# Retention block on eight cores: the opening of the kernel reordered, with separate semaphores for identity and vectors and finer norm batches

## The edit

Identity and vectors each get a semaphore: TensorE's first wait is for the identity alone, and the work on the vectors (`constant_columns`, and SiLU of `c`) stands behind the first tile's reads. The norm batches become three, one, three and one tiles. In the first half, blocks 0 and 1 of `x` are multiplied by the inverse norms first (`normal_x`), and scale and shift are applied by ScalarE (high part) and VectorE (whole value into a scratch tile, then the low part). The first block of the second half is made, rounded and differenced in two pieces of 256 columns. TensorE's sums for block 1 stand behind the first two key products, and the fills and turns around them are placed anew. The declarations of semaphores are left out below.

```diff
             squares_dve = mod1_rows[:, KT // 2:, :].rearrange("p k c -> p (k c)")
+            h_scratch = mod1_rows[:, 2:4, :].rearrange("p k c -> p (k c)")
             keys_stage = sb("keys_stage", [P, 4, UNIT], into=a)
...
         NORM_BANKS = [3, 6]
-        NORM_BATCHES = [(0, 4), (4, 2), (6, 2)]
+        NORM_BATCHES = [(0, 3), (3, 1), (4, 3), (7, 1)]
         FILL_BANK = 2
...
-            act.dma_start(ident[:, :], eye).then_inc(consts_in, 16)
-            act.dma_start(vecs[:, :], vec).then_inc(consts_in, 16)
-            act.wait_ge(consts_in, 32)
-            act.activation(cond[:, :], vecs[:, C_COND:C_COND + KT], ACT.Silu).then_inc(cond_done, 1)
+            act.dma_start(ident[:, :], eye).then_inc(ident_in, 16)
+            act.dma_start(vecs[:, :], vec).then_inc(vecs_in, 16)
+            act.wait_ge(setup_done, 1)
+            act.activation(x2_sq[:, 0:1], ones[:, 0:1], ACT.Silu)
...
             def read_norms(part):
-                act.wait_ge(norm_spread, (1, 3)[part])
+                act.wait_ge(norm_spread, (2, 4)[part])
                 if part == 1:
...
                     .then_inc(mod1_read, 1)
+            def first_h_high(kt):
+                act.wait_ge(h_made, h_count(kt, 0))
+                act.wait_ge(mods1_done, mod1_group(kt))
+                act.activation(xt[:, 0, 0, kt, :], xraw[0][:, kt, :], ACT.Identity, scale=gains[:, 0, kt:kt + 1],
+                               bias=shifts[:, 0, kt:kt + 1]).then_inc(h_hi, 1)
+            def h_high_pieces(kt, part):
+                for i in range(2):
+                    cols = slice(i * HALF // 2, (i + 1) * HALF // 2)
+                    act.wait_ge((piece_made, h_made)[i], 1 if i == 0 else h_count(kt, part))
+                    act.activation(xt[:, part, 0, kt, cols], xraw[part][:, kt, cols], ACT.Identity, bias=shifts[:, 0, kt:kt + 1])\
+                        .then_inc((piece_hi, h_hi)[i], 1)
...
             square(0)
             square(1)
             read_x(0)
+            act.wait_ge(vecs_in, 16)
+            act.activation(cond[:, :], vecs[:, C_COND:C_COND + KT], ACT.Silu).then_inc(cond_done, 1)
             square(2)
             read_x(1)
             square(3)
             read_x(2)
             read_x(3)
+            read_norms(0)
             read_mod1(0)
-            read_norms(0)
             first_unit_hi(0)
+            first_h_high(0)
             first_unit_hi(1)
-            h_high(0, 0)
             read_mod1(1)
+            first_h_high(1)
             square(4)
             read_x(4)
-            h_high(1, 0)
+            square(5)
             read_x(5)
-            square(5)
             square(7)
             read_x(6)
             read_x(7)
             weights_hi(W_K01 + 1, 1)
-            h_high(0, 1)
+            h_high_pieces(0, 1)
             h_high(1, 1)
             read_norms(1)
             read_mod1(2)
...
-            dve.wait_ge(consts_in, 32)
             adab = [vecs[:, C_ADAB + KT * m:C_ADAB + KT * (m + 1)] for m in range(6)]
-            for i, m in enumerate((SC1, SC2)):
-                v.tensor_scalar(bias1[:, i, :], adab[m], 1.0, None, ALU.add)
-            for i, c in enumerate((C_GMIX, C_GMLP)):
-                last = v.tensor_scalar(gain32[:, i, :], vecs[:, c:c + KT], float(D) ** 0.5, None, ALU.mult)
-            last.then_inc(vec_done, 1)
-            v.reduce_sum(quad_first[:, :], ident[:, 0:P:QUAD], axis=mybir.AxisListType.X)
-            dve.wait_ge(setup_done, 1)
-            dve.wait_ge(cond_done, 1)
-            for k in range(KT):
-                last = v.tensor_scalar(cond_cols[:, k, :], ones[:, 0:QUAD], cond[:, k:k + 1], None, ALU.mult)
-            last.then_inc(cond_cols_done, 1)
+            def constant_columns():
+                dve.wait_ge(vecs_in, 16)
+                for i, m in enumerate((SC1, SC2)):
+                    v.tensor_scalar(bias1[:, i, :], adab[m], 1.0, None, ALU.add)
+                for i, c in enumerate((C_GMIX, C_GMLP)):
+                    last = v.tensor_scalar(gain32[:, i, :], vecs[:, c:c + KT], float(D) ** 0.5, None, ALU.mult)
+                last.then_inc(vec_done, 1)
+                dve.wait_ge(ident_in, 16)
+                v.reduce_sum(quad_first[:, :], ident[:, 0:P:QUAD], axis=mybir.AxisListType.X)
+                dve.wait_ge(setup_done, 1)
+                dve.wait_ge(cond_done, 1)
+                for k in range(KT):
+                    last = v.tensor_scalar(cond_cols[:, k, :], ones[:, 0:QUAD], cond[:, k:k + 1], None, ALU.mult)
+                last.then_inc(cond_cols_done, 1)
...
+            def normal_x(kt):
+                dve.wait_ge(xt_raw[0], 4)
+                dve.wait_ge(norm_read, 1)
+                x = xraw[0][:, kt, :]
+                v.tensor_tensor(x, x, norms[:, half(0)], ALU.mult).then_inc(h_made, 1)
+            def first_h_whole(kt):
+                dve.wait_ge(mods1_done, mod1_group(kt))
+                dve.wait_ge(h_made, h_count(kt, 0))
+                if kt:
+                    dve.wait_ge(h_lo, kt)
+                v.tensor_scalar(h_scratch[:, :], xraw[0][:, kt, :], gains[:, 0, kt:kt + 1], shifts[:, 0, kt:kt + 1], ALU.mult, ALU.add)\
+                    .then_inc(h_whole, 1)
+            def first_h_low(kt):
+                dve.wait_ge(h_hi, h_count(kt, 0))
+                dve.wait_ge(h_whole, kt + 1)
+                low(xt[:, 0, 1, kt, :], h_scratch[:, :], xt[:, 0, 0, kt, :]).then_inc(h_lo, 1)
+            def make_h_pieces(kt, part):
+                dve.wait_ge(xt_raw[kt // 4], 4 * part + 4)
+                dve.wait_ge(mods1_done, mod1_group(kt))
+                dve.wait_ge(norm_spread, len(NORM_BATCHES))
+                for i in range(2):
+                    cols = slice(i * HALF // 2, (i + 1) * HALF // 2)
+                    x = xraw[part][:, kt, cols]
+                    v.scalar_tensor_tensor(x, x, gains[:, 0, kt:kt + 1], bank[NORM_BANKS[part]][:, cols], ALU.mult, ALU.mult)\
+                        .then_inc((piece_made, h_made)[i], 1)
+            def h_low_pieces(kt, part):
+                for i in range(2):
+                    cols = slice(i * HALF // 2, (i + 1) * HALF // 2)
+                    dve.wait_ge((piece_hi, h_hi)[i], 1 if i == 0 else h_count(kt, part))
+                    last = v.scalar_tensor_tensor(xt[:, part, 1, kt, cols], xraw[part][:, kt, cols], shifts[:, 0, kt:kt + 1],
+                                                  xt[:, part, 0, kt, cols].bitcast(F32), ALU.add, ALU.subtract)
+                last.then_inc(h_lo, 1)
             def h_low(kt, part):
...
                 v.tensor_tensor(shifts[:, 0, kts], sums1[:, 1, kts], adab[SH1][:, kts], ALU.add).then_inc(mods1_done, 1)
             read_x(0)
+            constant_columns()
             read_x(1)
             read_x(2)
             read_x(3)
             norm_diagonals(0)
+            norm_diagonals(1)
+            normal_x(0)
             mods1(0)
-            make_h(0, 0)
+            first_h_whole(0)
             first_unit_lo(0)
-            h_low(0, 0)
+            first_h_low(0)
+            normal_x(1)
             first_unit_lo(1)
             mods1(1)
-            make_h(1, 0)
+            first_h_whole(1)
+            first_h_low(1)
             read_x(4)
-            h_low(1, 0)
             read_x(5)
             square(6)
             read_x(6)
-            norm_diagonals(1)
             norm_diagonals(2)
             read_x(7)
-            make_h(0, 1)
+            norm_diagonals(3)
+            make_h_pieces(0, 1)
             make_h(1, 1)
-            h_low(0, 1)
+            h_low_pieces(0, 1)
             h_low(1, 1)
             weights_lo(W_K01 + 1, 1)
             gathered_mods1(2, 1)
...
             pe.wait_ge(setup_done, 1)
-            pe.wait_ge(consts_in, 32)
+            pe.wait_ge(ident_in, 16)
...
                 pe.wait_ge(norm_diag, done + 1)
-                pe.wait_ge(xt_raw[1], (2, 7, 7)[done])
+                pe.wait_ge(xt_raw[1], (2, 2, 7, 7)[done])
                 for i in range(first, first + count):
...
-            def mod1_rows_acc(kt):
+            def mod1_rows_acc(kt, parts=(0, 1)):
...
                     pe.wait_ge(mods1_done, mod1_group(kt) - 1)
-                for i in range(2):
-                    if kt < 2:
+                for i in parts:
+                    if kt == 0:
                         fill(2)
...
             pe.wait_ge(cond_cols_done, 1)
             pe.wait_ge(xt_raw[0], 2)
             fill(2)
-            mod1_rows_acc(0)
+            mod1_rows_acc(0, (0,))
             spread_norms(0)
+            spread_norms(1)
+            mod1_rows_acc(0, (1,))
+            fill(2)
             mod1_cols(0)
-            fill(4)
-            mod1_rows_acc(1)
+            fill(6)
             pe.wait_ge(first_split, 1)
             wait_h(0, 0)
             pe.wait_ge(xt_raw[1], 4)
             pe.wait_ge(norm_read, 1)
-            first_keys(0, EARLY[:1])
+            first_keys(0, EARLY[:2])
+            mod1_rows_acc(1)
```

(17 more changed lines are left out.)

## The computation

```python
cond = jax.nn.silu(c)
mod = cond @ ada_w[l] + ada_b[l]
sh1, sc1, gt1, sh2, sc2, gt2 = [m[:, None, :] for m in jnp.split(mod, 6, axis=-1)]
h = rms_norm(x, norm_mix_g[l]) * (1.0 + sc1) + sh1
y = retention(h, ret_w_in[j], ret_w_out[j])      # q, k, v, g = h @ w_in ...
x = x + (1.0 + gt1) * y
h = rms_norm(x, norm_mlp_g[l]) * (1.0 + sc2) + sh2
x = x + (1.0 + gt2) * squared_relu_mlp(h, mlp_w1[l], mlp_w2[l])
return rms_norm(x, final_norm_g)                 # x is (1, 1024, 1024)
```

## The kernel as it stood

| what | value |
|---|---|
| median of 3 runs | 376.0 us (375.31 to 376.45) |
| the profiled execution | 375.64 us |
| its span on the slowest core (core 2) | 373.8 us |
| spans of all cores | 371.3 (core 5) to 373.8 us |
| granted TensorE clock, all cores | 0.995 to 0.998 |
| TensorE (matmul) busy | 356.3 us, 95% |
| VectorE / ScalarE / GpSimd busy | 306.8 / 214.5 / 44.3 us |
| chain that ended last | PE 51%, issue 28%, DVE 16%, DMA 2% |
| HBM read | 103.67 MB |
| DMA rate, span's second to sixth fortieth | 314 to 339 GB/s |
| one of TensorE's sums for `mod1` (8 records) | 0.64 us |

### Its profile

One profiled execution on the slowest core, in us unless ns is written; L12 is line 12 of the kernel. 1 busy time (PEld: TensorE's weight loads), 2 busy tenths in 40 slices (PEclk: granted clock), 3 DMA queues, 4 the chain that ended last, 5 costly groups with the idle time before them and its releaser, 6 DMA issues.

```text
span 373.8 us, 4970 instructions; the slowest of 8 cores (371.3 to 373.8 us)
## 1 busy us (share of the span) xinstructions
PE 356.3 (95%) x1820; PEld 292.9 (78%) x1820; DVE 306.8 (82%) x398; ACT 214.5 (57%) x306; POOL 44.3 (12%) x35
## 2 busy tenths in 40 slices
PE   0999999999999999999999999999999999999993
PEld 0887777888888877899888888788877888888883
DVE  0567675989999999937999599599969998898885
ACT  1666343520013667656722298688479996987942
POOL 0102000085433910000000000120000000000000
PEclk9999999999999999999999999999999999999997
DMA  7999998713669999999799999679999999999911
GB/s 189 326 337 339 335 314 273 258 68 122 181 200 269 331 338 343 338 307 343 203 304 336 324 350 304 228 199 305 336 343 343 316 325 328 354 345 304 313 57 56
DMA packets 29052, 104.52 MB, mean 280 GB/s; under 512 B 3490, under 2 KB 3618, under 8 KB 28900
## 3 DMA queue, kind: packets, MB, share of 16 engines
q1 hardware_dynamic: 28228, 102.54, 84.1%
q0 software_dynamic: 368, 1.31, 1.2%
q10 hardware_dynamic: 432, 0.36, 0.3%
HBM read 103.67 MB, written 0.52 MB: 279 GB/s over the span
## 4 chain that ended last, share of the span: by engine, by line
PE 51%; issue 28%; DVE 16%; DMA 2%; ACT 1%; POOL 1%; POOLq 0%; ACTq 0%; DVEq 0%
PE bank L1219 13%; PE bank L1221 13%; PE bank L1220 12%; DVE wsplit L786 4%; PE bank L1459 4%; DVE sc_sum L931 3%; DVE gt_sum L931 3%; PE bank L1243 3%; DMA vecs<-vec_in 2%; PE bank L1270 2%; DVE krot L956 1%; PE bank L1470 1%; DVE scratch L958 1%; PE bank L1259 1%; DVE scratch L957 1%
## 5 line engine op out<-in xcount | busy, mean ns | idle before, releaser
L527 ACT ACTIVATE wsplit<-stage 128x1024 fp32r<-128x1024 f32 x51 | 52.8, 1060 | 60.5 <-DMA stage<-weights_in 40.4
L786 DVE TENSOR_TENSOR wsplit<-stage,wsplit 128x1024 fp32r<-128x1024 f32 x51 | 63.2, 1268 | 8.6 <-ACT wsplit L527 8.3
L1219 PE MATMUL bank<-xt,wsplit 128*128 128x512 f32 x128 | 51.4, 401 | 0.8 <-DVE xt L857 0.8
L1221 PE MATMUL bank<-xt,wsplit 128*128 128x512 f32 x128 | 49.9, 390 | 0.0
L1220 PE MATMUL bank<-xt,wsplit 128*128 128x512 f32 x128 | 49.9, 390 | 0.0
L786 DVE TENSOR_TENSOR wsplit<-mlp_stage,wsplit 128x1024 fp32r<-128x1024 f32 x31 | 35.9, 1218 | 0.8 <-ACT wsplit L527 0.8
L527 ACT ACTIVATE wsplit<-mlp_stage 128x1024 fp32r<-128x1024 f32 x31 | 31.3, 1057 | 2.2 <-PE bank L1221 2.1
L1219 PEld LDWEIGHTS bank<-xt,wsplit 128*128 128x128 f32 x128 | 24.0, 188 | 7.6 <-issue 1.8
L1221 PEld LDWEIGHTS bank<-xt,wsplit 128*128 128x128 f32 x128 | 24.0, 188 | 5.2
L786 DVE TENSOR_TENSOR wsplit<-rows_stage,wsplit 128x1024 fp32r<-128x1024 f32 x23 | 27.2, 1220 | 0.7 <-ACT wsplit L527 0.2
L1220 PEld LDWEIGHTS bank<-xt,wsplit 128*128 128x128 f32 x128 | 24.1, 188 | 4.4
(11 more groups left out here) (204 smaller groups left out, 760.2 us busy)
## 6 DMA issues: line engine op xcount, KB each, us to landing
stage<-weights_in SPq DMA_DIRECT2D x51, 512.0 KB, 11.3
mlp_stage<-weights_in SPq DMA_DIRECT2D x31, 512.0 KB, 18.1
stage<-mod_in SPq DMA_DIRECT2D x23, 512.0 KB, 11.6
rows_stage<-weights_in SPq DMA_DIRECT2D x23, 512.0 KB, 16.8
keys_stage<-mod_in SPq DMA_DIRECT2D x11, 512.0 KB, 14.2
zt_stage<-weights_in SPq DMA_DIRECT2D x11, 512.0 KB, 10.6
stage<-xtok_in SPq DMA_DIRECT2D x7, 512.0 KB, 13.9
x_stage<-weights_in SPq DMA_DIRECT2D x6, 512.0 KB, 9.1
```

The source lines that it names most:

```text
L527: act.activation(split_part(s, 0), staged_unit(p), ACT.Copy).then_inc(hi_made, 1)
L786: return v.tensor_tensor(into, value, high.bitcast(F32), ALU.subtract)
L1219: mm(into, stationary(0), moving(0), start=start, stop=False)
L1221: return mm(into, stationary(1), moving(0), start=False, stop=stop)
```

## Expected

The prediction took TensorE, busy 95% of the span, as the bound, with its early start deciding. Core 2 gains 1.5 to 2 us, core 5 about 1; the slowest core sets 376.0 - 1.8 = 374.2 us, range 372.7 to 375.6.

## Measured

New time over old: 1.0041, so close to no change.

The changed kernel is slower: ratio to the kernel before 1.0041, interval 1.0026 to 1.0056, about 1.5 us. The compared executions took 376.99 to 378.17 us, those of before 375.31 to 376.45. The profiled execution took 377.08 us, with core spans of 373.6 to 375.3 us (slowest: core 7). The forecast, 374.2 us, had the wrong sign. One caution for all that follows: on the chip of the first four experiments a lower granted clock stretched most cores from about 227 us on, so their totals (396 to 399 us, the kernel before included) say little; I compare their first 40 us, which lie ahead of it, and the spans of the cores whose mean clock stayed above 0.985.

A forecast was written before the change was run, and what follows sets the result against it.

The forecast's parts named there:

- its first step: Whole span: TensorE is busy for 95% and the waits follow it throughout, so its early start into steady running counts.
- the start: Opening: with identity no longer sharing the vectors' semaphore, transposes and squares begin up to 2.9 us sooner.
- booked as moved and so free: Behind the first key products: two block-1 sums of about 0.6 us each, counted as moved and not removed.
- The first keys come perhaps 2.5 us sooner.: First key products, at 22.96 us on core 2 before: perhaps 2.5 us sooner.
- The other side: Opening: TensorE idles, stays slow, last tile lands late; second half unmoved, 0.5 us lost, 376.5 us; no separate chance given.
- The last can't be squared before it lands; its square at about 27 us.: Last token tile on core 2: its landing limits the square, which moves from 28.62 to about 27 us.
- the forecast 1.8 us: Total time: the slowest core sets it, so 376.0 - 1.8 = 374.2 us; core 2 gains 1.5 to 2 us.
- The chain from the last square stays about as long; the pieces give nothing.: Last square to second half: inverse root through VectorE's first difference stays about as long; pieces are given nothing.
- What core 2 gains reaches the end.: Second half's start, 35.37 us on core 2: TensorE then runs without a gap that matters, so gains there reach the end.

The follow-up runs named there:

- the first four experiments: Kernel before with separate semaphores and later vector work (no usable ratio); changed kernel with sums put back (0.9996), tile 4 squared first (1.0027), or old norm batches (1.0044).

## Looking back

### Why the prediction was wrong

The prediction read the kernel rightly in its first step: TensorE is busy from the opening to the end, and what an opening gains or loses is in the total. It read the start rightly too (forecast up to 2.9 us sooner; the transposes begin 2.7 us sooner in the mean of the cores). It then failed at the middle, and the sign with it: TensorE's two sums for block 1, booked as moved and so free, cost more than the early start brought.

**The main cause.** The change moves TensorE's sums of scale and shift for block 1 behind the first two key sums. The forecast booked this as work moved and not removed, and so free. But the sums feed a chain: ScalarE reads them, TensorE folds them, VectorE makes the gains, ScalarE makes the block's high part, and in ScalarE's order the square of tile 4, which the norms of the second half need, stands behind. In the changed kernel ScalarE (core 5) waits 3.15 us for the sums while tile 4 has landed, then 1.20 us for the gains, since the change also put the high part ahead of that square, and squares it 5.0 us behind the first key product, where it was 0.8 us before. The kernel before with this one move took 377.62 us against 375.65 (ratio 1.0052, interval 1.0035 to 1.0069): it alone loses as much as the whole change (1.0041, 1.0026 to 1.0056). With the sums put back ahead of the keys in the changed kernel, the distance from the first key product to the second half's first fell from 15.03 to 13.17 us (12.41 before), and the spans of cores at full clock from 374.25 to 372.88 us, the level of before. With the turns of the tiles and ScalarE's and VectorE's order put back too, the distance was that of before (12.44 against 12.41 us) and the kernel took 0.9988 of before (0.9978 to 0.9998).

The Trainium skill, "PSUM — Partial Sum Buffer", section "Engine vs sequencer instructions", says that the queues of ScalarE, VectorE and GpSimd are strict FIFO. The trace agrees: on core 5 ScalarE stood 3.15 us in front of its read of the sums. Squaring tile 4 ahead of that read, the only edit, shortened the distance by 0.88 us.

**"The first keys come perhaps 2.5 us sooner."** They came 0.78 us sooner in the mean of the cores (21.38 to 20.60). On core 2, where the forecast was read, they did come 2.6 us sooner (22.96 to 20.34), but by luck: in the profile before that core had begun its transposes last (9.21 us) and taken 6.49 us for the 32 of them, where the quickest core took 5.19; in the changed kernel it took 6.05 us, less than the mean. Two things were left out of the forecast. First, the start is 2.7 us earlier, but the last of the first four tiles is turned only 0.62 us earlier. Of the 2.1 us lost, 1.1 is idle time, for tiles that have not landed (up to 1.7 us for one), and 1.0 is TensorE's slow rate (see "The other side"). Second, the sums that left the stretch ahead of the keys took 1.2 us of TensorE with them but shortened it by 0.3 only (7.26 to 6.96 us at the least), since the first key product then waits 0.84 us for VectorE's last difference of block 0 (done at 20.27 on core 5, the product at 20.36). Before, that difference had been done 0.4 us ahead of the key: there was no more than that to gain.

**"The last can't be squared before it lands; its square at about 27 us."** It was squared at 28.36 us on core 2, where I had said 27, and 1.3 us later than before in the mean of the cores (27.33 to 28.63). I took the landing for what would hold it; what held it was ScalarE's order. The landing does come in once the order is repaired: with only the semaphores changed, one core's square of tile 7 waited 1.63 us for data and reached the second half at 35.23 us, as late as the latest core before (35.37). So even a change with its order right would probably have brought the slowest core little of the forecast 1.8 us; the one tried, with everything of the change but its order, brought 0.4 us (375.26 against 375.65).

**"The chain from the last square stays about as long; the pieces give nothing."** Nearly right. From the start of tile 7's square to the first key product of the second half it was 6.64 us before and 7.00 now in the mean; the end of it, from VectorE's first product on, was 2.34 before and 2.38 now, so the pieces gave nothing. The rest is the finer batches: with four, two and two tiles again it was 6.62 us, and the distance between the two key products fell by 0.39 us, though the spans not at all (374.25). With the old order the finer batches cost nothing in the distance.

**"What core 2 gains reaches the end."** Right, with the sign turned: the second half begins 1.66 us later in the mean, the spans are 1.75 us longer. But reading it on core 2, the slowest of one profile, hid what was constant: 12.4 us from first key to second half where no landing interferes. Core 2's first product of the second half didn't move at all (35.37 both times) while those of the others came later.

**The other side.** The prediction's strongest way to lose was a TensorE that begins early, idles between tiles and stays longer at its slow rate, with the second half no sooner and 0.5 us lost. The first part of this happened: all cores idled, and seven of eight took longer for the transposes themselves. Core 4, timeline of the kernel before and then of the changed one:

```profile
8.87 5.19 PE L1243 MATMUL bank<-ident,stage 128*128 128x128 f32 x32 [8.87 <-DMA vecs<-vec_in]
```

```profile
4.63 1.94 PE L1312 MATMUL bank<-ident,stage 128*128 128x128 f32 x8 [4.63 <-DMA ident<-eye_in]
...
7.50 5.66 PE L1312 MATMUL bank<-ident,stage 128*128 128x128 f32 x24 [0.93 <-DMA stage<-xtok_in]
```

The same 32 transposes took 5.19 us before and 7.60 now, besides 0.93 us of idle time. In the mean of the cores they took 5.8 us before and 6.8 now: in both kernels they start 0.21 us apart at first and 0.11 later, and the rate doubled at about 12.6 us before and at about 12 us in the changed kernel, though that one had started 2.7 us sooner. Even so the transposes ended 0.62 us sooner in the mean, so this took back most of the gain, but made no loss.

On core 7 of the changed kernel, the slowest, the windows (stretch, length, busy us and instruction counts by engine, granted clock, DMA share, GB/s) read:

```profile
9.20:11.00 1.80, 0.17 (x2) 0.17 (x3) 1.70 (x9) 0.19 (x1) 0.00 (x0) 1.00 0.97 312
11.00:13.00 2.00, 1.91 (x14) 1.67 (x14) 0.69 (x1) 2.00 (x4) 0.76 (x2) 0.85 0.92 328
13.00:15.00 2.00, 2.00 (x12) 2.00 (x10) 1.29 (x3) 1.46 (x4) 1.17 (x3) 0.50 1.02 344
15.00:17.00 2.00, 2.00 (x18) 1.19 (x18) 0.07 (x1) 0.00 (x0) 0.00 (x0) 0.80 0.97 354
```

TensorE was busy 0.17 us of 1.80 while it waited for a tile, and then fell to 0.50 of its clock, the 1.2 GHz level. From transposes to first key this core took 7.99 us where the others took 6.96 to 7.02: about 1 us more on one core of eight. The Trainium skill, "TensorE: Matmul & The Clock Gate", section "What's actually happening", says that the clock stands at full or half rate according to how busy the engine has been; the 0.50 behind the idle stretch agrees. The slow rate can't be the main cause of the loss: the distance of 15.0 us from the first key product to the second half lies behind it and was the same on all cores, and the move of the sums alone lost 2.0 us (377.62 against 375.65) with no early start.

### What to carry to other kernels

Moving work behind something else is free only if nobody waits for its result: follow its consumers through every engine's own order, and look at what else stands behind the first instruction that will wait. A gain at the head of a stretch is capped by the engine that is next to be late; here its slack was 0.4 us, and a row with no idle time before it doesn't show that slack, one has to compare the end of the other engine's work with it. When cores get their data at different times, compare distances between marks over all cores, not one core's clock times.

### What the runs showed that I had not expected

- In the two profiles with the shared semaphore the first eight fill products (matmuls whose result nobody reads) behind the transposes took 1.06 us on all 16 cores. In the six with the early start they took over 1.1 us on 13 of 48 cores, up to 1.92, so TensorE was still, or again, at its lower rate there. Starting early and then waiting for tiles costs some of what it brings; over those 48 cores 2.55 us of earlier start ended the transposes 0.66 us sooner.
- The first transposes of every run start 0.21 us apart, later ones 0.11, while the windows print a granted clock of 1.00 for both. The trace's own record of the clock begins only where the rate doubles (core 5 of the kernel before: record from 11.12 us, transposes 0.11 us apart from 11.08; on all eight cores the two agree within 0.1 us). So the 1.00 printed ahead of that point is no reading of the clock.
- With only the separate semaphores added to the kernel before, the mean spans fell by about 0.75 us, but with a standard error of 0.3 and no usable total; whether it is faster as a whole stays open.
